# Stick-breaking branch of a two-block layer stack: gate and last product with their features on the partitions, no output transpositions

### Which function is being tuned?

```python
def hybrid_layer(...):
    proj = hn @ w_in
    ...
    y_sb = stick_breaking(sb_q, sb_k, sb_v) * jax.nn.silu(sb_g)
    ...
    y = jnp.concatenate([y_ret, y_ssd, y_sb, y_mem], axis=-1) @ w_out
    return x + rmsnorm(y, post_g)

def stick_breaking(q, k, v):            # 4 heads of 128 features, blocks of 128 tokens
    logits = jnp.einsum('bthd,bshd->bhts', q_blk, k) * scale
    causal = key_pos[None, :] < q_pos[:, None]
    log_beta = jax.nn.log_sigmoid(logits)
    log_1mb = jnp.where(causal, jax.nn.log_sigmoid(-logits), 0.0)
    tail = lax.cumsum(log_1mb, axis=3, reverse=True) - log_1mb
    w = jnp.where(causal, jnp.exp(log_beta + tail), 0.0)
    return jnp.einsum('bhts,bshd->bthd', w, v)
```

### Which lines change?

The gate SG is computed in the wide form, so its features are on the partitions. Its four banks are added up by VectorE (`both_halves`, four reductions) into `g2T`, behind VectorE's split of RK; ScalarE then applies Silu in place to the whole 128 x 1024 (behind its split of RK, and once VectorE has drained SG3). The last product of a head takes the value as the stationary operand and the weights as the moving one (`stick_apply`, two matmuls, of 256 and 128 columns), so its result has features on the partitions too. `stick_out` multiplies it by the gate. The transpositions YS and the jobs YS0 and YS1 are gone; in their place ScalarE makes the high part by four copies of 128 x 256 from SBUF, VectorE the low part by four subtractions (`stick_lower`), and TensorE waits for `stick_low` before the output tile O2. In `SECOND_JOBS` SG has four places in place of two, and YS none.

```diff
--- before.py
+++ after.py
@@ -318,8 +318,8 @@
 SECOND_JOBS = (
     "MV0 MV1 P00 P01 P10 P11 XB0 XB1 XB2 XB3 XB4 XB5 XB6 XB7 Z0 Z1 DT MQ0 MQ1 MQ2 MQ3 DN XT0 XT1 CB0 CB1 MG0 MG1 AC "
     "LM0 LM1 AR0 SQ0 SQ1 SQ2 SQ3 AM0 AM1 LM2 LM3 PY0 AR1 SK0 SK1 SK2 SK3 PM0 PM1 AM2 AM3 PY1 AR2 SV0 SV1 "
-    "PM2 PM3 LS0 PY2 AR3 SG0 SG1 LS1 TS0 PY3 YM0 YM1 RQ0 RQ1 PS0 LS2 TS1 RK0 RK1 PS1 LS3 TS2 YD0 YD1 "
-    "RV0 RV1 PS2 TS3 QR0 QR1 RG0 RG1 PS3 KR0 KR1 OY00 OY01 OY10 OY11 LR0 LR1 YS0 YS1 "
+    "PM2 PM3 LS0 PY2 AR3 SG0 SG1 SG2 SG3 LS1 TS0 PY3 YM0 YM1 RQ0 RQ1 PS0 LS2 TS1 RK0 RK1 PS1 LS3 TS2 YD0 YD1 "
+    "RV0 RV1 PS2 TS3 QR0 QR1 RG0 RG1 PS3 KR0 KR1 OY00 OY01 OY10 OY11 LR0 LR1 "
     "LR2 LR3 PR0 PR1 PR2 PR3 YR0 YR1 MK0 MK1").split()
 
 
@@ -388,7 +388,7 @@
     if kind in SECOND_TILES:
         if kind == "MK":
             return ("EK", 1) if tile[1] == 0 else ("MK1", tile[1] - 1)
-        special = {"X0": "XB3", "X1": "XB7", "MQ": "MQ3", "SQ": "SQ3", "SK": "SK3", "DT": "DT", "O0": "OY11", "O1": None, "O2": None, "O3": None}
+        special = {"X0": "XB3", "X1": "XB7", "MQ": "MQ3", "SQ": "SQ3", "SK": "SK3", "SG": "SG3", "DT": "DT", "O0": "OY11", "O1": None, "O2": None, "O3": None}
         job = special[kind] if kind in special else kind + "1"
         return None if job is None else (job, tile[1])
     if kind in ("EG", "EU") and tile[1] == "m":
@@ -704,6 +704,7 @@
         cb = [w1[:, 2, :], w1[:, 3, :]]
         dtT = w1[:, 0, 0:SEQ]
         sbw = shaped(flat(xbc)[:, 0:4 * TRI], 4, TRI)
+        g2T = shaped(flat(g2), 4, SEQ)
         rq = shaped(flat(kmT), TB, 512)
         rk = shaped(flat(qmT), TB, 512)
         yr = shaped(flat(q2T), TB, 512)
@@ -763,6 +764,7 @@
         seg_ready, seg_exp, seg_w = sem("seg_ready"), sem("seg_exp"), sem("seg_w")
         ssd_y, ssd_sq, ssd_n = sem("ssd_y"), sem("ssd_sq"), sem("ssd_n")
         sb_abs, sb_ln, sb_sp, sb_d, sb_w = sem("sb_abs"), sem("sb_ln"), sem("sb_sp"), sem("sb_d"), sem("sb_w")
+        stick_gate, stick_y, stick_low = sem("stick_gate"), sem("stick_y"), sem("stick_low")
         ret_q, ret_var, ret_r, ret_y = sem("ret_q"), sem("ret_var"), sem("ret_r"), sem("ret_y")
         post_sq = sem("post_sq")
         dve_step, act_step, pool_step = sem("dve_step"), sem("act_step"), sem("pool_step")
@@ -1721,6 +1723,14 @@
                     o = begin(job, l)
                     apply_causal(o, (0, P), P, w, lambda b: v[:, b, hd * P:(hd + 1) * P]).then_inc(*end(job, l))
 
+                def stick_apply(hd):
+                    pe.wait_ge(sb_w, at(l, 4, hd + 1))
+                    w, d = sbw[:, hd % 2, :], slice(hd * P, (hd + 1) * P)
+                    o = begin(f"PS{hd}", l)
+                    pe.matmul(o[:, 0:SEQ], v2[:, 0, d], w[:, 0:SEQ], start=True, stop=False)
+                    pe.matmul(o[:, P:SEQ], v2[:, 1, d], w[:, SEQ:TRI], start=False,
+                              stop=True).then_inc(*end(f"PS{hd}", l))
+
                 def branch_turn(name, src, ready):
                     for b in range(TB):
                         pe.wait_ge(*ready)
@@ -1819,29 +1829,29 @@
                 causal("LS0", k2T[:, 0, :], q2T[:, 0, :])
                 ssd_apply(2)
                 ssd_row_sums(3)
-                by_rows("SG", ["SG0", "SG1"])
+                by_wide("SG", ["SG0", "SG1", "SG2", "SG3"])
                 causal("LS1", k2T[:, 1, :], q2T[:, 1, :])
                 stick_sums(0)
                 ssd_apply(3)
                 branch_turn("YM", gm, drained("PM3", l))
                 by_rows("RQ", ["RQ0", "RQ1"])
                 pe.wait_ge(*drained("SV1", l))
-                head_apply("PS0", sbw[:, 0, :], v2, 0, (sb_w, at(l, 4, 1)))
+                stick_apply(0)
                 causal("LS2", k2T[:, 2, :], q2T[:, 2, :])
                 stick_sums(1)
                 by_rows("RK", ["RK0", "RK1"])
-                head_apply("PS1", sbw[:, 1, :], v2, 1, (sb_w, at(l, 4, 2)))
+                stick_apply(1)
                 causal("LS3", k2T[:, 3, :], q2T[:, 3, :])
                 stick_sums(2)
                 branch_turn("YD", zs, (ssd_n, l + 1))
                 by_rows("RV", ["RV0", "RV1"])
-                head_apply("PS2", sbw[:, 0, :], v2, 2, (sb_w, at(l, 4, 3)))
+                stick_apply(2)
                 stick_sums(3)
                 for b in range(TB):
                     pe.wait_ge(ret_q, at(l, 4, b + 1))
                     turn(f"QR{b}", [rq[:, b, k * P:(k + 1) * P] for k in range(4)], l)
                 by_rows("RG", ["RG0", "RG1"])
-                head_apply("PS3", sbw[:, 1, :], v2, 3, (sb_w, at(l, 4, 4)))
+                stick_apply(3)
                 for b in range(TB):
                     pe.wait_ge(ret_q, at(l, 4, 2 + b + 1))
                     turn(f"KR{b}", [rk[:, b, k * P:(k + 1) * P] for k in range(4)], l)
@@ -1851,7 +1861,6 @@
                 pe.wait_ge(*drained("QR1", l))
                 causal("LR0", k2T[:, 0, :], q2T[:, 0, :])
                 causal("LR1", k2T[:, 1, :], q2T[:, 1, :])
-                branch_turn("YS", g2, drained("PS3", l))
                 pe.wait_ge(*drained("YM1", l))
                 out_tile(3)
                 causal("LR2", k2T[:, 2, :], q2T[:, 2, :])
@@ -1859,7 +1868,7 @@
                 pe.wait_ge(*drained("RV1", l))
                 for hd in range(4):
                     head_apply(f"PR{hd}", w1[:, hd, :], vm, hd, drained(f"LR{hd}", l))
-                pe.wait_ge(*drained("YS1", l))
+                pe.wait_ge(stick_low, at(l, 4, 4))
                 out_tile(2, between={1: lambda: branch_turn("YR", yr, (ret_y, l + 1))})
                 last_out_tile()
 
@@ -2529,9 +2538,9 @@
                 split(("RQ", l))
                 stick_ln(0)
                 seg_exponential(3)
-                copy2(g2[:, 0, :], "SG0", func=ACT.Silu)
-                copy2(g2[:, 1, :], "SG1", func=ACT.Silu)
                 split(("RK", l))
+                act.wait_ge(*drained("SG3", l))
+                act.activation(flat(g2T), flat(g2T), ACT.Silu).then_inc(stick_gate, 1)
                 log_exp()
                 stick_ln(1)
                 stick_exp(0)
@@ -2568,8 +2577,9 @@
                 log_exp()
                 for b in range(TB):
                     copy2(k2T[:, :, b * P:(b + 1) * P], f"KR{b}")
-                for b in range(TB):
-                    y_high(2, f"YS{b}", b)
+                for hd in range(4):
+                    act.wait_ge(stick_y, at(l, 4, hd + 1))
+                    act.activation(yT_high[:, 8 + hd, :], g2T[:, hd, :], ACT.Copy).then_inc(y_in, 1)
                 split(("O2", l))
                 split(("O0", l))
                 act.wait_ge(ret_var, l + 1)
@@ -3363,7 +3373,7 @@
 
                 def y_lower(k, job, b, n):
                     s = slice(b * P, (b + 1) * P)
-                    dve.wait_ge(y_in, at(l, 8, n + 1))
+                    dve.wait_ge(y_in, at(l, 10, n + 1))
                     dve.tensor_tensor(y_lows[k][:, :, s], shaped(out_of(job)[:, :], 4, P),
                                       yT_high[:, 4 * k:4 * k + 4, s].bitcast(F32), ALU.subtract).then_inc(*fr(job))
 
@@ -3394,10 +3404,17 @@
                     dve.sem_inc(*fr(f"TS{hd}"))
 
                 def stick_out(hd):
-                    g = g2[:, :, hd * P:(hd + 1) * P]
-                    dve.wait_ge(*drained("SG1", l))
+                    g = g2T[:, hd, :]
+                    dve.wait_ge(stick_gate, l + 1)
                     dve.wait_ge(*full(f"PS{hd}", l))
-                    dve.tensor_tensor(g, shaped(out_of(f"PS{hd}")[:, 0:SEQ], TB, P), g, ALU.mult).then_inc(*fr(f"PS{hd}"))
+                    link(dve.tensor_tensor(g, out_of(f"PS{hd}")[:, 0:SEQ], g, ALU.mult))
+                    dve.sem_inc(*fr(f"PS{hd}"))
+                    dve.sem_inc(stick_y, 1)
+
+                def stick_lower(hd):
+                    dve.wait_ge(y_in, at(l, 10, 4 + hd + 1))
+                    dve.tensor_tensor(y_lows[2][:, hd, :], g2T[:, hd, :], yT_high[:, 8 + hd, :].bitcast(F32),
+                                      ALU.subtract).then_inc(stick_low, 1)
 
                 def rotate(job, dst, b):
                     dve.wait_ge(*full(job, l))
@@ -3539,6 +3556,8 @@
                 stick_logits(1)
                 stick_less(0)
                 split(("RK", l))
+                for j in range(4):
+                    both_halves(g2T[:, j, :], f"SG{j}", l)
                 stick_softplus(1)
                 ssd_out(3)
                 for b in range(TB):
@@ -3574,8 +3593,8 @@
                 split(("O3", l))
                 for hd in range(4):
                     if hd == 2:
-                        for b in range(TB):
-                            y_lower(2, f"YS{b}", b, 4 + b)
+                        for k in range(4):
+                            stick_lower(k)
                         split(("O2", l))
                     dve.wait_ge(*full(f"LR{hd}", l))
                     dve.tensor_tensor(w1[:, hd, :], out_of(f"LR{hd}")[:, 0:TRI], decay[:, hd, :],
@@ -3606,7 +3625,7 @@
```

(2 more changed lines are left out.)

### What does the profiler show before the change?

The page is one execution under the profiler, slowest core; times in us unless marked ns, Lnnn a source line. Parts: engine busy times, 40 slices in busy tenths (PEclk is TensorE's granted clock), DMA queues, the critical chain, the costliest instruction groups (busy, mean ns, idle before and its releaser), DMA issues.

```text
span 2045.9 us, 39090 instructions
## 1 busy us (share of the span) xinstructions
PE 2034.8 (99%) x17579; PEld 1356.0 (66%) x17579; DVE 901.1 (44%) x1251; ACT 670.3 (33%) x896; POOL 46.6 (2%) x69
## 2 busy tenths in 40 slices
PE   9999999999999999999999999999999999999998
PEld 6888888888889353434434353535347888888887
DVE  6777554467776100101010101010126777677775
ACT  5575543455755100000000000000005645456452
POOL 4100000000000000000000000000000000000000
PEclk9999999999999999999999999999999999999999
DMA  9654565554546999999999999999997544465342
GB/s 319 157 184 155 205 209 189 189 180 152 199 160 228 408 419 411 403 420 403 420 398 419 403 419 394 420 403 420 410 404 270 181 146 150 155 203 181 128 165 84
DMA packets 160048, 570.81 MB, mean 279 GB/s; under 512 B 13209, under 2 KB 26273, under 8 KB 128898
## 3 DMA queue, kind: packets, MB, share of 16 engines
q1 hardware_dynamic: 151040, 546.74, 70.7%
q0 software_dynamic: 5280, 17.16, 2.6%
q10 hardware_dynamic: 3554, 4.33, 0.6%
HBM read 562.80 MB, written 5.39 MB: 278 GB/s over the span
## 4 chain that ended last, share of the span: by engine, by line
PE 98%; DMA 1%; DVE 0%; ACT 0%; DVEq 0%; issue 0%; POOL 0%; SPq 0%; ACTq 0%; POOLq 0%
PE bank L1045 40%; PE bank L1400 28%; PE bank L1432 13%; PE bank L1100 5%; PE bank L1107 3%; PE bank L1118 2%; PE bank L1051 1%; DMA ring<-moe_w_down 1%; PE bank L1144 0%; PE bank L1657 0%; PE bank L1664 0%; PE bank L1665 0%; PE bank L1685 0%; PE bank L1671 0%; PE bank L1663 0%; PE bank L1154 0%
## 5 line engine op out<-in xcount | busy, mean ns | idle before, releaser
L1045 PE MATMUL bank<-halves_r,x_both 128*128 128x512 f32 x2624 | 607.8, 390 | 0.0
L1400 PE MATMUL bank<-ring,xT 128*32 128x512 f32 (+1 forms) x6144 | 580.4, 539 | 0.0
L1045 PEld LDWEIGHTS bank<-halves_r,x_both 128*128 128x128 f32 x2624 | 489.9, 188 | 101.7 <-issue 1.5
L1400 PEld LDWEIGHTS bank<-ring,xT 128*32 128x32 f32 x6144 | 198.8, 110 | 372.9 <-issue 371.4
L2618 DVE TENSOR_TENSOR halves_r<-ring,halves_r 128x2048 fp32r<-128x2048 f32 x170 | 384.0, 2287 | 132.7 <-ACT halves_r L2045 131.1
L2045 ACT ACTIVATE halves_r<-ring 128x2048 fp32r<-128x2048 f32 x172 | 325.1, 1914 | 187.9 <-DMA ring<-w_in 74.6
L3147 DVE TENSOR_TENSOR arena<-arena,bank 128x512 f32<-128x512 f32 (+1 forms) x48 | 29.8, 620 | 727.6 <-PE bank L1400 726.2
L1432 PE MATMUL bank<-ring,arena 128*32 128x256 f32 x5376 | 293.4, 379 | 0.9 <-DMA ring<-moe_w_down 0.7
L1432 PEld LDWEIGHTS bank<-ring,arena 128*32 128x32 f32 x5376 | 175.7, 110 | 116.4 <-issue 5.4
L2232 ACT ACTIVATE arena<-bank 128x512 f32<-128x512 f32 (+1 forms) x58 | 32.1, 553 | 460.8 <-PE bank L1400 428.5
L1100 PE MATMUL bank<-x_both,halves_r 128*128 128x512 f32 x448 | 107.3, 392 | 0.3 <-DVE x_both L3433 0.3
(11 more groups left out here) (412 smaller groups left out, 1551.7 us busy)
## 6 DMA issues: line engine op xcount, KB each, us to landing
ring<-moe_w_gate_up SPq DMA_DIRECT2D x128, 1024.0 KB
ring<-moe_w_down SPq DMA_DIRECT2D x112, 1024.0 KB
ring<-w_in SPq DMA_DIRECT2D x99, 1024.0 KB, 5.1
ring<-moe_w_gate_up SPq DMA_DIRECT2D x128, 768.0 KB
ring<-w_out SPq DMA_DIRECT2D x24, 1024.0 KB, 4.9
ring<-ffn_w_gate_up SPq DMA_DIRECT2D x20, 1024.0 KB, 5.2
ring<-ffn_w_down SPq DMA_DIRECT2D x11, 1024.0 KB, 4.9
ring<-w_in SPq DMA_DIRECT2D x18, 512.0 KB, 6.1
```

Of the source, the lines that this page charges most:

```text
L1045: return pe.matmul(o[:, a:a + n], x[:, c, b * P:(b + 1) * P], w[:, k, col:col + n], **flags)
L1400: mm = pe.matmul(shaped(o[i][GROUP * z:GROUP * (z + 1), 0:u], u // P, P), xg[:, c, GROUP * i:GROUP * (i + 1)], w[:, q, z, :, :], start=c == 0,
```

### How long did it take before?

| | us |
|---|---|
| median of 3 timed executions | 2046.41 |
| lowest and highest | 2045.88, 2047.19 |
| the profiled execution, its own time | 2047.67 |
| its span, first to last instruction | 2045.9 |
| busy: TensorE, VectorE, ScalarE | 2034.8, 901.1, 670.3 |
| SG tile starts, layer 0 | 1673.05 |
| RQ tile starts, layer 0 and layer 1 | 1687.26 and 1937.09 |

### What was predicted before the run?

TensorE's own instruction stream was taken to set the end. 2046.4 + 10.2 (two layers of 5.99 - 0.88, bank stall less saved transpositions) + 1.6 for the clock = 2058.2, said as 2058; range 2053.5 to 2062.5.

### Did it help?

Change in run time: +0.62%.

The changed kernel took 2060.24 us (median of 6, 2058.18 to 2060.74), the kernel before 2046.79 (median of 6, 2045.88 to 2047.33): 1.0062 times as long, 95% interval 1.0052 to 1.0072, 13.45 us more. The profiled execution took 2060.26 us for a span of 2058.5, 12.6 more than the 2045.9 of before. The forecast was 2058.0.

What follows compares the result with a forecast made beforehand.

Steps and rivals of the forecast that it cites:

- TensorE's own work: SG tile 0.22 us longer, last products unchanged, eight YS transpositions gone for 0.88: -0.66 a layer, -1.3 in all.
- rival 1: The work only: VectorE's reductions are not in the way and TensorE saves 1.3 us, 2045.1; chance 0.05.
- The wait at YM1: TensorE waits at YM1 for SG0's bank, emptied by VectorE behind its RK split, 1687.08 to 1691.96: 4.9 us a layer.
- The second wait, of 0.7 at RQ: After turning YM1, TensorE waits 0.7 us for SG2's bank; RQ starts at 1693.25, 5.99 us late.
- Silu and the softplus: Silu waits for SG3's drain until 1693.80, takes 1.04; VectorE's softplus starts at 1697.2, its queue 6.17 us later.
- The reserve at RV: RV1 needs RK0's bank, reserve 1.15 us; with TensorE already 5.99 late, 0.97 is left and nothing is added.
- rival 2: Banks pass unnoticed, but Silu's place makes RV wait for RK0's bank: 4.1 us a layer, 2054.6; chance 0.06.
- The clock: RQ's first matmuls at half clock after each stall: bounds 0 and 1.8 us, 0.8 taken, 1.6 in all.
- the likeliest case: Bank stall with a clock loss between none and 1.8 us a stall, 2056.6 to 2060.2; chance 0.72.
- Rival 3: The clock stays low for longer after each stall, 3.5 us a stall: 2063.6; chance 0.10.
- The rest: ScalarE's four copies and VectorE's four subtractions before O2 are hidden; without cover at most 3.2 us a layer.

Runs made afterwards that it cites:

- e2_fill: Against e1_early, VectorE's split of RK's first half also moved ahead of the four SG reductions; 2044.59 us, ratio 0.9989 to the kernel before.
- e1_early: Changed kernel with VectorE's four SG reductions moved ahead of the second head's logits, from behind the split of RK; 2045.64 us, ratio 0.9992 to the kernel before.
- e8_half: Changed kernel with the four reductions directly ahead of the split of RK, behind the second head's logits; 2049.44 us, ratio 1.0013 to the kernel before.
- e4_busy: Changed kernel with 20 extra 128x512 multiplications on TensorE into YM0's bank before YM0 is turned; 2056.92 us, ratio 1.0049 to the kernel before.
- e3_late_silu: Against e2_fill, Silu held as late as in the changed kernel by two VectorE maxima behind the split of RK; 2059.81 us, ratio 1.0062.
- e6_busy10: Changed kernel with 10 extra 128x512 multiplications on TensorE before YM0 is turned; 2060.49 us against 2046.03 for the kernel before.
- e7_busy14: Changed kernel with 14 extra 128x512 multiplications on TensorE before YM0 is turned; 2057.51 us against 2046.03 for the kernel before.

### Why was the prediction right, and where not?

- **TensorE's own work.** SG takes 11.12 us (1683.23 - 1672.11), 11.11 said. Where YS stood, O3 now starts 0.14 behind the last product (e2_fill, 1752.34 to 1752.48) instead of 1.02, so 0.88 as said. In all 0.77 and 0.87 a layer by e1_early and e2_fill, and not 0.66. The 0.11 of layer 0 between them comes in hundredths: SG's 0.23 has shrunk to 0.17 by the start of RK, to 0.14 by that of RV and to 0.10 behind O1, as RQ's tile takes 0.03 less and each small product 0.01 or 0.02 less than before. The 0.21 of layer 1 stays open. The 1.3 us of rival 1 are thus what the change is worth where its places are right, and e1_early and e2_fill are that rival made true.
- **The wait at YM1.** 4.83 us twice, 4.9 said. RQ 6.02 and 6.00 later, 5.99 said. e1_early and e8_half show its cause.
- **The second wait, of 0.7 at RQ.** It doesn't stand in the list. Its end was right, its form was not: at half clock the transpositions of YM1 fill the time (1.09 us for the four), and only e4_busy shows the gap, 0.52.
- **Silu and the softplus.** Silu starts 20.76 us behind SG; 1693.8 - 1673.05 = 20.75 was said. It takes 1.06, 1.04 said. The softplus follows at 24.24, 24.1 said, so VectorE is 6.2 late.
- **The reserve at RV.** No wait, as said, but what is left was mis-sized: 0.97 was forecast. In e4_busy, with the clock out of the way, RK0's bank is read by 46.29 us behind SG and RV starts at 46.70; less 0.15 for the signal (RK0's bank in e3_late_silu free at 1718.18 + 0.41, RV at 1718.75) some 0.3 is left. The way from the softplus to that bank grew from 21.20 to 21.63 us. So the bank's cost and Silu's are nearly equal, and rival 2, priced at 2054.6, costs 2059.8 when it is made (e3_late_silu): 0.5 more of wait a layer, 1.6 a layer of clock that I hadn't given it, and 1.1 in which the kernel before was slower in that timing (2047.5 for 2046.4).
- **The clock: the step that failed.** Bounds of 0 to 1.8 us a stall, 0.8 taken, 1.6 in all. The trace has 1.93 and 1.55, 3.5 in all, and e4_busy gets 3.6 back. One stall lies above the upper bound. The mechanism was right; the term was too small since I took the middle between "none" and the start of the kernel, although the start was the one row that bore on it (1.55 a stall by its six slow matmuls). 10.2 + 3.5 = 13.7, and the medians differ by 13.45, where my sum had 11.8. The time, 2060.24, thus lies at the very edge of what I gave the likeliest case (2056.6 to 2060.2); the width of the stated range holds it, not the size of this term. Rival 3, 3.5 a stall, was twice too high.
- **The rest.** The four copies and subtractions cost nothing; O2 doesn't wait.

The Trainium skill's rule (TensorE: Matmul & The Clock Gate, "Why this matters for your kernels"), that gaps between bursts send the array back to its slow clock, is borne out: 0.50 in the windows of the changed kernel, and 1.00 in e4_busy, where the gap is filled with work. The gaps that it warns of are longer than those of 2.46 to 2.48 us in e3_late_silu and e6_busy10, which did it here as well. To fill the gap is still the poorer cure here: taking the wait away (e1_early) gives 6 us a layer, and the clock besides.

### What carries over to other kernels?

When a tile takes more places in a round of banks, go down the list and ask of every job behind it whose bank it now gets, which engine empties that one, and what stands ahead of the emptying in that engine's queue. Where two waits of like size lie one behind the other, the one that you see hides the other, so price both and move both. A pause of TensorE in front of a dense tile is to be priced with its clock, here 1.2 to 1.9 us on top of waits of 2.5 us and more.

### What did the runs show of the hardware?

- TensorE's pause costs twice. After 2.5 to 4.8 us of standing still the granted clock went to 0.50 in all eight cases, and it was back at 1.00 some 3.6 to 5.3 us after work had begun again. In the changed kernel it fell 1.5 and 2.3 us before TensorE began again, in the other six cases 0.2 to 0.7 us behind that. After 1.57 us and, behind the transpositions, 0.52, it fell in one of two like cases (e7_busy14, layer 1, 1.7 us after work had begun again), after 1.87 us alone in neither of two (e3_late_silu), and after 0.4 and 0.5 in none (e8_half).
- The load of ScalarE's table takes 1.28 us (1693.94), and the activation behind it starts at 1695.24, 1.30 after the load's start: no further time for the change of table is to be seen here.
- The four banks of a wide tile are ready for their reader one by one: in e1_early VectorE's first reduction starts 1.25 us before TensorE leaves the tile.
- Executions of one and the same kernel differ by 2 to 5 us, and the start of SG, ahead of which nothing was changed, by up to 3.7 over the profiles; differences of 1 to 2 us are read from the distance between two tiles, which repeats to 0.01 (249.05 in three profiles).
